# Another order for the first transfers, row broadcasts in the odd layer, the last gate ahead of the MLP

**Profiler page.** The page is one execution under the profiler, slowest core; times in us unless marked ns, Lnnn a source line. Parts: engine busy times, 40 slices in busy tenths (PEclk is TensorE's granted clock), DMA queues, the critical chain, the costliest instruction groups (busy, mean ns, idle before and its releaser), DMA issues.

```text
span 448.5 us, 6455 instructions; the slowest of 8 cores (442.4 to 448.5 us)
## 1 busy us (share of the span) xinstructions
PE 361.8 (81%) x2265; PEld 265.4 (59%) x2265; DVE 277.7 (62%) x280; ACT 233.8 (52%) x231; POOL 92.7 (21%) x63
## 2 busy tenths in 40 slices
PE   0697199998893999999999448893929999999991
PEld 0332066786652777877777235562717778878770
DVE  3001555793846588888797425743667878887943
ACT  3010835266437578675862435425166776867721
POOL 2000950278400022020210040318040120202002
PEclk9956589999997999999999959997987999999996
DMA  7999998898999999999999999999999999999961
GB/s 202 341 347 350 338 316 289 294 327 271 313 343 348 342 349 346 350 324 328 335 350 352 340 351 343 308 341 341 346 346 344 351 345 307 347 339 343 349 232 47
DMA packets 20953, 144.35 MB, mean 322 GB/s; under 512 B 2529, under 2 KB 2785, under 8 KB 3769
## 3 DMA queue, kind: packets, MB, share of 16 engines
q1 hardware_dynamic: 20698, 143.38, 94.3%
q0 software_dynamic: 224, 0.57, 0.3%
HBM read 142.84 MB, written 1.09 MB: 321 GB/s over the span
## 4 chain that ended last, share of the span: by engine, by line
PE 41%; DMA 27%; DVE 12%; ACT 10%; issue 5%; SPq 3%; ACTq 0%; DVEq 0%
PE psum L544 30%; DMA raw<-in_stream 27%; DVE w_lo L928 6%; ACT w_hi L738 5%; PE psum L502 3%; PE psum L649 3%; ACT r L821 2%; SPq L371 2%; PE psum L477 2%; PE psum L559 1%; ACT h L772 1%; DVE h L1008 1%; PE psum L489 1%; DVE x L1030 1%; DVE h_lo L1014 1%
## 5 line engine op out<-in xcount | busy, mean ns | idle before, releaser
L928 DVE TENSOR_TENSOR w_lo<-raw,w_hi 128x2048 fp32r<-128x2048 f32 x78 | 182.8, 2362 | 63.3 <-ACT w_hi L738 62.6
L738 ACT ACTIVATE w_hi<-raw 128x2048 fp32r<-128x2048 f32 x86 | 163.6, 1914 | 79.0 <-DMA raw<-in_stream 43.4
L544 PE MATMUL psum<-w_hi,h_hi 128*128 128x512 f32 x248 | 104.0, 420 | 45.3 <-DVE w_lo L928 26.3
L544 PE MATMUL psum<-w_lo,h_hi 128*128 128x512 f32 x248 | 100.9, 407 | 0.0
L544 PE MATMUL psum<-w_hi,h_lo 128*128 128x512 f32 x248 | 100.6, 406 | 0.0
L544 PEld LDWEIGHTS psum<-w_hi,h_hi 128*128 128x128 f32 x248 | 49.4, 199 | 65.5 <-issue 55.6
L502 PE MATMUL psum<-raw,cT 128*32 128x256 f32 x768 | 51.1, 410 | 11.5 <-DMA raw<-in_stream 11.4
L438 POOL TENSOR_TENSOR r<-r 128x1024 f32<-128x1024 f32 x8 | 22.0, 2754 | 166.9 <-ACT r L821 166.9
L544 PEld LDWEIGHTS psum<-w_hi,h_lo 128*128 128x128 f32 x248 | 49.0, 197 | 11.1
L544 PEld LDWEIGHTS psum<-w_lo,h_hi 128*128 128x128 f32 x248 | 49.3, 199 | 9.7
L432 POOL TENSOR_TENSOR w_lo<-raw,w_hi 128x2048 fp32r<-128x2048 f32 x8 | 36.2, 4543 | 84.7 <-ACT w_hi L738 84.7
(11 more groups left out here) (120 smaller groups left out, 287.8 us busy)
## 6 DMA issues: line engine op xcount, KB each, us to landing
raw<-in_stream SPq DMA_DIRECT2D x134, 1024.0 KB, 20.9
x<-in_x SPq DMA_DIRECT2D x1, 512.0 KB, 3.3
ws_t<-in_ws_t SPq DMA_DIRECT2D x1, 512.0 KB, 24.2
out_y<-xn SPq DMA_DIRECT2D x2, 256.0 KB, 2.2
slot<-in_slot SPq DMA_DIRECT2D x1, 421.0 KB, 6.2
w_pool<-in_w_pool SPq DMA_DIRECT2D x1, 256.0 KB, 23.7
hist<-in_hist SPq DMA_DIRECT2D x1, 152.0 KB
out_state<-hist POOLq DMA_DIRECT2D x1, 152.0 KB, 6.4
```

What stands on the lines that cost most here:

```text
L544: mm = nc.tensor.matmul(out[:, b, :], act[a][:, k0 + kk, :], w[c][:, src:src + BANK], start=(first and kk == 0 and i == 0), stop=(last and ...
L738: sc.activation(w_hi[:, s % PARTS, :], raw[:, n % RING, :], ACT.Copy).then_inc(hi_ready, 1)
L928: dv.tensor_tensor(w_lo[:, s % PARTS, :], raw[:, n % RING, :], w_hi[:, s % PARTS, :].bitcast(F32), ALU.subtract).then_inc(lo_ready, 1)
```

**Timings so far.**

| what | before |
|---|---|
| median of the timed runs | 450.92 us |
| the profiled execution / its span on the slowest core | 450.14 us / 448.5 us |
| spans of the 8 cores | 442.4 to 448.5 us |
| busy: TensorE, VectorE, ScalarE, GpSimd | 361.8, 277.7, 233.8, 92.7 us |
| moved by DMA, mean over the span | 144.35 MB, 322 GB/s |
| chain that ended last | PE 41%, DMA 27%, DVE 12%, ACT 10% |
| splitting a block: `w_hi` on ScalarE, `w_lo` on VectorE, `w_lo` on GpSimd | 1914, 2362, 4543 ns |
| squares of 128x1024 on GpSimd, eight of them | 2754 ns each |
| last instruction that issues a block, then the first store of the output | 417.5 us, 445.38 us |

**Reference program.**

```python
def trunk(x, c, ...):
    for l in range(2):
        sh1, sc1, gt1, sh2, sc2, gt2 = silu(c) @ w_ada[l] + b_ada[l]      # 6 x 1024 from 1024
        h = rmsnorm(x, g_mix[l]) * (1 + sc1) + sh1
        if l == 0:   # even: conv module (31 taps, layernorm, silu) | causal pooling, w_in 1024x1536, w_out 1024x1024
            out = concat(silu(layernorm(conv(a * sigmoid(gate)))), pooled @ w_pool) @ w_out_ab
        else:        # odd: u, v = h @ w_in_c (1024x2048)
            v = layernorm(v, g_v, b_v)
            out = (u * (tril(w_s) @ v + b_s)) @ w_out_c
        x = x + gt1 * out
        h = rmsnorm(x, g_ffn[l]) * (1 + sc2) + sh2
        x = x + gt2 * (relu(h @ w_ffn1[l]) ** 2 @ w_ffn2[l])              # 1024x4096, 4096x1024
    return rmsnorm(x, g_final), histories, v
```

**Patch.** The conditioning vectors and the stream's first block are issued ahead of `x`, the identity is loaded apart from the other constants, and those, histories and gate biases are issued behind the stream's eighth block. The rows are broadcast around the odd layer's first modulation. In the first norm VectorE makes both halves of the modulated rows. The halves of the weights that GpSimd split go to VectorE, the squares of the MLP to ScalarE. Dummy activations load ScalarE's tables early. The last gate's blocks and products stand ahead of the last MLP, and the final norm is computed in two halves.

```diff
--- before.py
+++ after.py
@@ -127,7 +127,7 @@
     return [*ada(0, SH1, SC1), *four("in_ab"), ("in_pool", 0), ("in_pool", 1), *ada(0, SH2, SC2, GT1),
             *[("out_ab", c) for c in OUT_AB_ORDER], *ada(0, GT2), *shift1[:2], *ffn0[:2], *shift1[2:], *ffn0[2:],
             *ada(1, SC1), *gate1[:2], *four("in_v")[:2], *gate1[2:], *four("in_v")[2:], *four("in_u"), *ada(1, SH2),
-            *four("out_c"), *ada(1, SC2), *ffn_order(1), *ada(1, GT2)]
...
 
-    uses = [(("xt", N_X, 0), "T0"), (("xt", N_X, 1), "T1"), ("halo_t", "F0"),
-            (("ada", 0, SH1), "F1"), ("g_v", "Y"), ("b_v", "F1"), (("ada", 0, SC1), "Y"), ("g_final", "F1"),
+    uses = [(("ada", 0, SH1), "F1"), (("xt", N_X, 0), "T0"), (("xt", N_X, 1), "T1"), (("ada", 0, SC1), "Y"),
+            ("halo_t", "F0"),
             ("in_ab", "F0"), ("in_ab_halo", "Y"), ("in_pool", "F1"),
             ("a_t", "T1"), ("a_halo_t", "F0"), (("ada", 0, SH2), "T0"), ("pool_d", "F1"), ("conv_pe", "F0"),
...
         f, t = (lambda q: (("f", layer, q), f"F{q % 2}")), (lambda q: [(("ft", layer, q, b), f"T{b}") for b in range(2)])
-        last = [(("ada", 1, GT2), "T0"), (("gate", 1, GT2, 0), "F0"), (("gate", 1, GT2, 1), "F1")] if layer else []
-        return [f(0), f(1), *t(0), (("ffn", layer), "Y"), f(2), *t(1), f(3), *t(2), *t(3), *last]
+        return [f(0), f(1), *t(0), (("ffn", layer), "Y"), f(2), *t(1), f(3), *t(2), *t(3)]
 
...
 
     uses += ffn(0)
-    uses += [(("ada", 1, SC1), "F0"), (("xt", N_ODD, 0), "T0"), (("xt", N_ODD, 1), "T1"), (("ada", 1, GT1), "F1"),
+    uses += [("g_v", "F1"), (("ada", 1, SC1), "F0"), ("b_v", "F1"), (("xt", N_ODD, 0), "T0"), (("xt", N_ODD, 1), "T1"),
+             ("g_final", "Y"), (("ada", 1, GT1), "F1"),
              ("in_v", "F0"), ("in_u", "F1"), ("spatial", "F0"), (("gate", 1, GT1), "Y"), (("ada", 1, SH2), "F1"),
              (("yt", 0), "T0"), (("yt", 1), "T1"), ("out_c", "Y"),
-             (("ada", 1, SC2), "F0"), (("xt", N_FFN1, 0), "T0"), (("xt", N_FFN1, 1), "T1")]
+             (("ada", 1, SC2), "F0"), (("xt", N_FFN1, 0), "T0"), (("xt", N_FFN1, 1), "T1"),
+             (("ada", 1, GT2), "F1"), (("gate", 1, GT2), "Y")]
     uses += ffn(1)
     count, of = {}, {}
     for name, region in uses:
...
         def parts_ready(eng, s):
-
-            pool, count = LO_COUNT[s]
-            eng.wait_ge(pool_lo_ready if pool else lo_ready, count)
+            eng.wait_ge(lo_ready, s + 1)
...
+            sp.dma_start(c_rows[:, :, :], I["c"]).then_inc(c_loaded, 16)
+            stream(0, 1)
             sp.dma_start(x[:, :], I["x"]).then_inc(x_loaded, 16)
-            sp.dma_start(c_rows[:, :, :], I["c"]).then_inc(c_loaded, 16)
-            sp.dma_start(x_halo[:, :], I["x_halo"]).then_inc(x_loaded, 16)
-            sp.dma_start(slot[:, :], I["slot"]).then_inc(slot_loaded, 16)
-            sp.dma_start(rows[:, :, :], I["rows"]).then_inc(rows_loaded, 16)
+            stream(1, 2)
+            sp.dma_start(slot[:, C_IDENT:C_IDENT + P], I["slot"][:, C_IDENT:C_IDENT + P]).then_inc(ident_loaded, 16)
+            sp.dma_start(x_halo[:, :], I["x_halo"]).then_inc(halo_loaded, 16)
             sp.dma_start(vec[:, :], I["vec"]).then_inc(vec_loaded, 16)
-            stream(0, 4)
-
+            stream(2, 8)
+
+            sp.dma_start(slot[:, C_SEL:], I["slot"][:, C_SEL:]).then_inc(slot_loaded, 16)
             sp.wait_ge(zeroed, 2)
             sp.dma_start(hist[0:USED, :], I["hist"]).then_inc(hist_loaded, 16)
             sp.dma_start(hist_halo[:, :, :], I["hist_halo"]).then_inc(hist_loaded, 16)
             for g in range(GROUPS):
                 sp.dma_start(gate_bias[32 * g:32 * g + 2, :, :], I["gate_bias"][g]).then_inc(bias_loaded, 16)
-            stream(4, 8)
+            stream(8, RING)
             sp.dma_start(w_pool[:, :, :], I["w_pool"]).then_inc(pool_w_loaded, 16)
-            stream(8, RING)
+            sp.dma_start(rows[:, :, :], I["rows"]).then_inc(rows_loaded, 16)
             sp.dma_start(ws_t[:, :, :], I["ws_t"]).then_inc(ws_loaded, 16)
             stream(RING, len(ORDER))
...
-            def squares(layer, q):
-                n = layer * QUARTERS + q
-                pool.wait_ge(relu_ready, n + 1)
-                g.tensor_tensor(r[:, q % 2, :], r[:, q % 2, :], r[:, q % 2, :], ALU.mult).then_inc(square_ready, 1)
-
-            for c in (2, 3, 0):
-                weights_lo(("out_ab", c))
...
-            for q in range(QUARTERS):
-                squares(0, q)
-            for name in (("in_v", 1), ("in_u", 3)):
-                weights_lo(name)
             pool.wait_ge(v_ready, 1)
             g.dma_start(O["v"], v[0:USED, :]).then_inc(v_stored, 16)
-            for name in (("out_c", 0), ("out_c", 1), ("ffn1", 1, 0, 0)):
-                weights_lo(name)
-            for q in range(QUARTERS):
-                squares(1, q)
-
-            pool.wait_ge(first_product, 1)
-            g.tensor_tensor(x[:, FIRST], x[:, FIRST], xn[:, FIRST], ALU.add).then_inc(x_added, 1)
-            pool.wait_ge(x_added, 2 * len(GATED))
-            g.tensor_tensor(u[:, FIRST], x[:, FIRST], g_final[:, FIRST], ALU.mult).then_inc(scaled, 1)
...
-            pe.wait_ge(slot_loaded, 16)
+            pe.wait_ge(c_silu, 1)
+            ada(0, SH1)
+            pe.wait_ge(ident_loaded, 16)
             norm_transposes(N_X, xn)
+            ada(0, SC1, 0, 2)
             pe.wait_ge(xn_ready, XN_OF[N_HALO] + 1)
             transposes("halo_t", [x_halo[:, k * P:(k + 1) * P] for k in range(KT)], HALO)
-            pe.wait_ge(c_silu, 1)
-            ada(0, SH1)
-            pe.wait_ge(const_ready, 3)
-            pe.wait_ge(rows_loaded, 16)
-            broadcast("g_v", 0)
-            broadcast("b_v", 1)
-            ada(0, SC1)
-            broadcast("g_final", 2)
+            ada(0, SC1, 2, 4)
...
-            ada(1, SC1)
+            pe.wait_ge(const_ready, 3)
+            pe.wait_ge(rows_loaded, 16)
+            broadcast("g_v", 0)
+            ada(1, SC1, 0, 3)
+            broadcast("b_v", 1)
+            ada(1, SC1, 3, 4)
             norm_transposes(N_ODD, xn)
+            broadcast("g_final", 2)
             ada(1, GT1, 0, 2)
             piece_ready((N_ODD, 1))
...
             projection("out_c", (h_hi, h_lo))
             ada(1, SC2)
+            ada(1, GT2, 0, 1)
             norm_transposes(N_FFN1, xn)
+            ada(1, GT2, 1, 4)
+            gate(1, GT2, 3)
             ffn(1, N_FFN1)
-            ada(1, GT2)
-            last_gate()
...
+            def table_of(function):
+
+                own.step(sc.activation(stat[:, N_X, 19:20], eps[:, :], function))
+                own.after()
...
                         sc.activation(r[:, q % 2, :], wide(at(f)), ACT.Relu).then_inc(relu_ready, 1)
                         act.wait_ge(relu_ready, layer * QUARTERS + q + 1)
                         act.sem_inc(freed(f), 1)
+                        sc.activation(r[:, q % 2, :], r[:, q % 2, :], ACT.Square).then_inc(square_ready, 1)
...
-            for dst, name in ((g_v, "g_v"), (b_v, "b_v"), (g_final, "g_final")):
-                copy_out(dst, name)
-            norm_pieces_hi(0, N_X, SH1, SC1)
-            four_hi("in_ab")
+            weights_hi(("in_ab", 0))
+            for b in range(2):
+                made_hi(h_hi[:, 4 * b:4 * b + 4, :], h[:, 4 * b:4 * b + 4, :], (N_X, b))
+            four_hi("in_ab", 1, 4)
             four_hi("in_pool", 0, 2)
 
+            table_of(ACT.Sigmoid)
...
                 weights_hi(("out_ab", c))
+            table_of(ACT.Sqrt)
             std(N_CONV)
+            table_of(ACT.Sigmoid)
             weights_hi(("out_ab", 0))
 
...
+            table_of(ACT.Sqrt)
             copy_out(gates[:, 0, :], ("gate", 0, GT1))
...
+            copy_out(g_v, "g_v")
             added_std(1, N_ODD)
+            copy_out(b_v, "b_v")
             norm_pieces_hi(1, N_ODD, SH1, SC1)
+            copy_out(g_final, "g_final")
             four_hi("in_v")
...
-            four_hi("out_c", 0, 2)
             psum_pieces_hi(h_hi, [("yt", 0), ("yt", 1)])
-            four_hi("out_c", 2, 4)
+            four_hi("out_c")
             added_std(2, N_FFN1)
+            norm_pieces_hi(1, N_FFN1, SH2, SC2)
             ffn_hi(1, 0, 1)
-            norm_pieces_hi(1, N_FFN1, SH2, SC2)
+            copy_out(gates[:, 1, :], ("gate", 1, GT2))
             ffn_hi(1, 1, PARTS)
             ffn(1)
...
-            act.wait_ge(v_stored, 16)
-            act.wait_ge(sum_half, len(GATED))
-            sc.activation(v[:, 0:BANK], at(("ffn", 1))[:, 0, :], ACT.Copy).then_inc(sum_copied, 1)
-            full(act, ("ffn", 1))
-            sc.activation(v[:, BANK:D], at(("ffn", 1))[:, 1, :], ACT.Copy).then_inc(sum_copied, 1)
-            added_std(3, N_FINAL)
-
+            squares, with_eps = [stat[:, N_FINAL, i:i + 1] for i in (14, 17)], stat[:, N_FINAL, 18:19]
+            for b in range(2):
+
+                act.wait_ge(x_added, 2 * len(GATED) - 1 + b)
+                cols = slice(b * BANK, (b + 1) * BANK)
```

(97 more changed lines are left out.)

**Effect.** Change in run time: +0.4%.

The changed kernel takes 453.01 us (median of 27 runs) against 451.55 us (median of 26): a ratio of 1.004, 95% interval 1.003 to 1.005, so about 1.8 us slower. The ratio is taken from fast executions alone, since some executions of the kernel before ran in a slower state. The forecast was 444.5 us.

A forecast was written before the change was run, and what follows sets the result against it. The weight stream was taken to bound most of the kernel, with VectorE, ScalarE and TensorE just behind. 450.9 - 6 (stream) - 1 (tail) + 1 (squares) = about 445 us; predicted 444.5 us, range 438.5 to 449.5.

The forecast's parts named there:

- the parts around the gate: All but the gate's move: stream of weights ending about 6 us earlier, squares on ScalarE costing about 1 us.
- The stream of weights: Whole kernel: weight transfers end about 6 us earlier, 5.5 us from the first projection, perhaps 1 us from table loads.
- The stalls of the even layer: Even layer, two 20 us stretches at 280 and 288 GB/s: against 350, about 4 + 4 us of idle transfers.
- the premise: Last MLP: transfers and TensorE both near their limit, so the end moves only if the stream ends earlier.
- The head: Chain to the first projection: broadcast removed, VectorE making both halves, first weights converted beforehand; 5.5 us counted, not 10.
- The further 1 us: Convolution's end: subtractions moved to VectorE about cancel the relief there; table loads leave perhaps 1 us.
- The end behind the stream: Tail: some 7 us of gate work goes, but 7.5 us of last block plus 7 us follow, against 15.5 us before.
- The other side: Broadcasts of 11 us before the odd layer's norm and later MLP blocks stop the ring; 453 us, no separate chance.
- Squares on ScalarE: MLP: ScalarE's turn 1 us longer a quarter, less VectorE's relief, about 1 us in all.
- The small operation of 4.45 us: Convolution's end: a tiny VectorE operation lasts 4.45 us beside three GpSimd subtractions, which on VectorE take 2.3 us each.
- The broadcasts in the odd layer: Odd layer: row broadcasts fall where the product engine waits for transfers, so no cost was put down.

**Why the prediction was wrong.**

**The main cause.** The last gate's four blocks, 4 MB that need 12 us of the stream, were moved ahead of the last MLP. The MLP's first block came 11 us later (taken up at 339.12 us in place of 327.90, after a wait of 4.33 us), TensorE began the MLP 6.6 us later (343.57 against 336.95) and needed 3.0 us longer for it. That is 9.6 us against the 6.3 us that the shorter end saved (13.7 us down to 7.4): 3.3 us of span in the two profiled executions, 1.8 us by the ratio of the times. With the four transfers left out and every product and copy left in its place, that wait was gone, the MLP began 3.3 us sooner, and the kernel took 0.991 of the kernel before, in place of 1.004. The two ratios are of different chips, so that the transfers held the MLP's start is shown, and that they cost the full 6 us is not. With the same transfers left out where the gate is last, the kernel before took 1.0007 of itself. The move made in the kernel before, with the MLP's first block split on VectorE, cost 4.9 us (ratio 1.0108).

**The move is not the whole loss.** With the gate put back last and all other parts as changed, the kernel took 1.0075 of the kernel before, 3.4 us more. So the parts around the gate, forecast to gain 5 us, lost 3.4 where the gate is last, and gained 3.1 where it is ahead (1.004 against 1.0108). The prices do not add up: each change alone makes the kernel slower, and both together cost less than either.

**The stream of weights was to end 6 us earlier, and the kernel with it: the first step that failed.** The stalls of the even layer, where the transfers stood idle, did go. But they were priced as GB/s against 350, which counts a lower rate as idleness. The row of one core (core 5) from 60 to 121 us, before and after:

```profile
60.00:121.00 61.00, 56.96 (x569) 42.71 (x561) 39.64 (x90) 32.08 (x57) 27.22 (x25) 1.00 0.91 297
```

```profile
60.00:121.00 61.00, 56.51 (x550) 42.27 (x549) 42.09 (x94) 31.76 (x60) 18.37 (x24) 0.97 0.98 320
```

At full share both rates are about 326 GB/s (297/0.91, 320/0.98). Over the eight cores the share rises from 0.95 to 0.99, which is 2.6 us of 61, and the slowest core is no guide to them. The shares of all cores summed from 426 us on put the stream's end at 431.1 us before and 429.6 after: 1.5 us (on the slowest core 433.0 and 430.9). And the premise failed that the end moves only with the stream's end: with the gate's 4 MB left out at its end, the kernel before was no faster. Undoing the head and the broadcasts cost the changed kernel 2.5 us.

The Trainium skill, "HBM Reference", "Specifications (TRN2)", states that two cores share their domain's bandwidth, and that a core streaming alone gets well above its share. By that a stall of one core is partly used by its neighbour, and ending it returns less than its length. The trace agrees as far as it goes: before the change, from 431 to 432 us, core 5 moved 418 GB/s while core 4 moved nothing, and core 3 moved 410 while core 2 moved 16.

**The head was to bring the first product 5.5 us earlier:** it brought 4.6 (54.93 to 50.29). That the first projection's block stays queued behind masks and histories was allowed for. This step held nearly in full. The further 1 us put down for ScalarE's table loads was an estimate that no run tried alone.

**The end behind the stream was to shrink by 1 us, from 15.5 us to 14.5: the second step that failed.** It grew to 20.9 us on the slowest core (430.9 to 451.8). Taken with 1 us for the squares, the forecast was no change; it is the larger part of the miss, 5.4 us, beside 3.9 us of the stream. I took the last product to end 7.5 us behind the stream. It ended 13.5 us behind it, at 444.4 us, and the last block's rounding waited for TensorE, not for a transfer. The delay arose at the MLP's start and was not made up. Rounding, subtraction and product take turns at 24.4 us for 8 blocks, and the stream brings 8 blocks in 24.7 us (8.4 MB at 340 GB/s), so neither has time to spare. As a price of the gate's move alone the 1 us was near: on top of the other parts the move gained 1.6 us. But that is luck, as it is 5.9 us of later start against 6.4 us of shorter end, and the later start was not in the sum.

The other side was named as 453 us, because the broadcasts lie on the way to the odd layer's norm, the later MLP blocks stop the ring again, and nothing is won back at the end. The number came true, the reasons did not: the transfers' share on the slowest core was 0.99 or more from 121 us to 428, the end was 6.3 us shorter, and the broadcasts with the head were a gain.

**Squares on ScalarE were to cost 1 us.** With the gate last, each of the MLP's turns is about 0.5 us longer (0.86 on ScalarE less 0.37 on VectorE), some 2 us in four: twice what was put down. With the gate ahead the price does not show: with the squares back on GpSimd the changed kernel took 1.0049 of the kernel before, and waits for the stream filled the room.

**The small operation of 4.45 us** on VectorE beside GpSimd's subtractions went down to 0.18 us, as read. The Trainium skill, "GPSIMD Engine Reference", "Key points", states that GpSimd shares its interfaces to SBUF with VectorE, and that they contend when VectorE's instruction has two inputs in SBUF, as this one has. The two durations agree with that.

**The broadcasts in the odd layer** were argued to be free. Head and broadcasts together are worth 2.5 us in the changed kernel; the broadcasts alone were not tried.

**What stays open.** With the gate last, the row addition ahead of the last MLP comes 2.0 us later than before in the mean of the cores, though the head is 4.6 us faster. The low halves moved from GpSimd to VectorE, the table loads and the broadcasts were not tried one by one.

**What to carry to other kernels.**

In a stream through a ring, the order decides whose transfers are hidden. Blocks that cost little compute and much transfer (here 3.6 us of products for 12 us of stream) were free behind the last heavy block, where the engines were still working off the ring. In front of it they delayed its first block by nearly their full length (11 of 12 us) and its start by some 6; shortening the tail by moving them has to be set against that. Before pricing an earlier end of a stream, find out whether the end hangs on it: leave out its last blocks and time the kernel. Price a stall of the transfers by their busy share over all cores, not by GB/s on the slowest, and look for where the first block of the next stage lands before summing up its end.

**What the runs showed that I had not expected.**

- The gate's move ahead of the last MLP cost 4.9 us in the kernel before, and in the changed kernel it was a gain of 1.6 us (1.0075 with the gate last, 1.004 with it ahead). The shorter end is 6.4 us in both. But in the kernel before the MLP started 9.8 us later by it (a mean of 344.6 us against 334.8) and got 2.6 us longer, in the changed kernel 5.9 us later (342.7 against 336.8) and 0.2 longer, as there the MLP had already got a later start and the longer turns of its engines. The price of a move belongs to the kernel that it is made in.
- With the gate's four unsplit blocks in the middle of the last MLP, ScalarE stopped for 7.32 us and work behind it in its list that needed no transfer (the rounding of `ft_hi`, at 389.11 us) came only after that.
- With the transfers never idle, the rate still fell at the same times in both kernels: 334 and 332 GB/s from 194 to 232 us, 326 and 327 from 280 to 309, 326 and 324 from 360 to 384, against 346 and 344 from 232 to 280. What causes it was not tried.
